# Six expert places in an arena shared with the mixer's buffers, layers and experts written out, and a next layer that begins by token tile

**Profile.** The page is one execution under the profiler, slowest core; times in us unless marked ns, Lnnn a source line. Parts: engine busy times, 40 slices in busy tenths (PEclk is TensorE's granted clock), DMA queues, the critical chain, the costliest instruction groups (busy, mean ns, idle before and its releaser), DMA issues.

```text
span 1463.6 us, 18136 instructions
## 1 busy us (share of the span) xinstructions
PE 1196.9 (82%) x6798; PEld 694.3 (47%) x6798; DVE 452.3 (31%) x1025; ACT 305.7 (21%) x879; POOL 236.3 (16%) x201
## 2 busy tenths in 40 slices
PE   4999978897959878788459999788789498888782
PEld 2555555563435444444235566456544254444441
DVE  2012157752152211112230211676511522111123
ACT  2011056671010000000020101466611100000001
POOL 1011003301003222221100110052200122212110
PEclk9999998898968999999879999999989699999996
DMA  8123200054037999999432150000721289999994
GB/s 256 51 84 99 43 1 1 1 210 164 8 136 244 383 392 393 390 385 392 183 105 86 47 137 2 0 1 2 289 85 63 98 294 393 393 387 394 386 360 187
DMA packets 83790, 275.48 MB, mean 188 GB/s; under 512 B 19967, under 2 KB 42495, under 8 KB 66060
## 3 DMA queue, kind: packets, MB, share of 16 engines
q1 hardware_dynamic: 71628, 251.21, 46.2%
q0 software_dynamic: 10944, 19.22, 4.1%
q10 hardware_dynamic: 1152, 4.19, 0.7%
HBM read 268.76 MB, written 23.11 MB: 199 GB/s over the span
## 4 chain that ended last, share of the span: by engine, by line
PE 61%; DMA 22%; DVE 7%; issue 4%; SPq 3%; ACT 2%; POOL 1%; ACTq 0%; POOLq 0%; another core or an unknown queue 0%; DVEq 0%
DMA big<-in_moe_w_up 20%; PE ps L578 20%; PE ps L775 9%; PE ps L728 8%; PE ps L644 4%; PE ps L787 4%; PE ps L677 3%; PE ps L536 3%; PE ps L662 3%; PE ps L767 2%; DMA big<-expert_out 1%; DVE big L1209 1%; SPq L443 1%; SPq L432 1%; PE ps L738 1%
## 5 line engine op out<-in xcount | busy, mean ns | idle before, releaser
L775 PE MATMUL ps<-big,hT 128*64 128x256 f32 x2048 | 281.4, 410 | 76.5 <-DMA big<-in_moe_w_up 74.5
L578 PE MATMUL ps<-big,hT 128*128 128x384 f32 (+1 forms) x896 | 290.6, 486 | 0.5 <-ACT cposT L853 0.5
L775 PEld LDWEIGHTS ps<-big,hT 128*64 128x64 f32 x2048 | 140.1, 143 | 188.7 <-issue 135.8
L578 PEld LDWEIGHTS ps<-big,hT 128*128 128x128 f32 x896 | 170.2, 191 | 114.9 <-issue 1.7
L853 ACT ACTIVATE big<-ps 128x256 f32<-128x256 f32 (+5 forms) x274 | 107.4, 438 | 296.3 <-PE ps L578 217.1
L853 ACT ACTIVATE hT<-ps 128x128 f32<-128x128 f32 x128 | 35.5, 278 | 536.4 <-PE ps L781 309.1
L1394 DVE TENSOR_TENSOR hT<-ps,g_ffn 128x512 f32<-128x512 f32 x66 | 45.6, 691 | 290.3 <-PE ps L767 290.3
L1519 POOL DMA_INDIRECT expert_out<-sq,to_row x64 | 65.2, 1019 | 396.6 <-DVE sq L1405 326.6
L1455 POOL TENSOR_TENSOR rs<-ss,neghalf 128x8 f32<-128x8 f32 (+6 forms) x20 | 41.8, 2090 | 540.4 <-DVE ss L1066 540.4
L787 PE MATMUL ps<-big,hT 128*64 128x512 f32 x512 | 121.1, 593 | 0.9 <-ACT hT L853 0.9
L728 PE MATMUL ps<-big,hT 128*128 128x512 f32 x256 | 110.3, 593 | 1.8 <-ACT hT L853 1.8
(11 more groups left out here) (218 smaller groups left out, 1094.7 us busy)
## 6 DMA issues: line engine op xcount, KB each, us to landing
big<-in_moe_w_gate SPq DMA_DIRECT2D x64, 1024.0 KB, 23.5
big<-in_moe_w_up SPq DMA_DIRECT2D x64, 1024.0 KB, 26.2
big<-in_moe_w_down SPq DMA_DIRECT2D x64, 1024.0 KB, 21.5
big<-in_w_in SPq DMA_DIRECT2D x12, 1536.0 KB, 7.0
big<-in_w_out SPq DMA_DIRECT2D x2, 4096.0 KB, 13.4
big<-expert_out SPq DMA_DIRECT2D x8, 1024.0 KB, 8.5
xo<-in_nsa_cmp_w SPq DMA_DIRECT2D x4, 1024.0 KB, 13.0
expert_in<-xo ACTq DMA_DIRECT2D x8, 512.0 KB, 12.4
```

The lines of the kernel that those rows point to most:

```text
L578: ins = mm(ps[:, t, 0:n], hTc[:, k, t * P:(t + 1) * P], win[c % 2][:, k, 0:n], start=k == 0, stop=k == KC - 1)
L775: ins = mm(ps[c * S:(c + 1) * S, 2 + s % 2, 0:FH].rearrange("p (g f) -> p g f", g=2), xeT[s % 2][:, k, :], ring_gu[s][:, :, k, c * P:(c + ...
```

**Old kernel.**

| what | before |
|---|---|
| median of 3 runs | 1467.88 us (1465.06 to 1468.0) |
| profiled execution, its own time | 1465.42 us |
| its span in the trace | 1463.6 us, mean granted TensorE clock 0.923 |
| PE busy / DVE / ACT / POOL | 1196.9 us (82%) / 452.3 / 305.7 / 236.3 |
| chain that ended last, by engine | PE 61%, DMA 22%, DVE 7%, issue 4% |
| the chain's largest lines | DMA of moe_w_up 20%, PE L578 (input projection) 20%, PE L775 (gate and up) 9%, PE L728 (output projection) 8% |
| PE L775 idle before it | 76.5 us, of which 74.5 waited for the DMA of moe_w_up |
| HBM read / written | 268.76 MB / 23.11 MB |

**Computes.**

```python
B, S, D = 1, 512, 1024; L = 2; 4 head groups of 256 channels; 32 experts, hidden 256, top 2
for l in range(L):
    h = rms_norm(x, attn_norm[l])
    x = x + mixer(h, ..., w_in[l], ..., w_out[l])     # proj = h @ w_in[l] (1024 x 2668), four attention groups, o @ w_out
    h = rms_norm(x, ffn_norm[l])
    x = x + hier_moe(h, ...)

def hier_moe(h, w_group, b_group, w_expert, b_expert, w_gate, w_up, w_down):
    ...                                               # group by argmax, two experts of its eight, weights top_w
    y = jnp.zeros_like(t)
    for e in range(MOE_EXPERTS):
        a = jax.nn.silu(t @ w_gate[e]) * (t @ w_up[e])    # 1024 x 256 each
        y = y + combine[:, e:e + 1] * (a @ w_down[e])     # 256 x 1024
    return y.reshape(B, S, D)
```

**Change tried.**

`xo`, `gn`, `gs` and `big` become parts of one arena of six places of 24 KB a partition. Expert weights pass through six places instead of four; places 2 and 3 lie on the output projection's weights, 4 on the end of the head buffers and the bias tables, 5 on the bias tables and `xo`. Experts 0, 1, 4, then 2, 3, then 5 are loaded ahead of the expert stage, as their places come free. Because the bias tables are overwritten, GpSimd loads them again in the second layer. The loops over layers and experts are written out, semaphores count on over both layers instead of being cleared, and the drains and the barrier are gone. The first two column chunks of the next layer's input weights are requested when four experts are still to run. At the head of a layer each tile is added up, normalised, transposed and projected on its own: TensorE transposes tile t, and then projects tile t-1. Waits on per-layer semaphores are rewritten as `at(name, n)` all through, which isn't shown where nothing else changes.

```diff
@@ -53,6 +53,7 @@
 NOVER = 2 * T // S - 1
 NTILE = NE + NOVER
 NSLOT = NTILE * S
+NRING, SLOT = 6, 3 * 1024 * FH // P
...
@@ -124,12 +125,15 @@
         ones = sb("ones", [P, P])
         neghalf = sb("neghalf", [P, 64])
         x = sb("x", [P, NT, D])
-        xo = sb("xo", [P, NT * D])
         hT = sb("hT", [P, NT * D])
-        big = sb("big", [P, NT * COLS + NSL * T])
+        arena = sb("arena", [P, NRING * SLOT])
         sq = sb("sq", [P, 3584])
-        gn = sb("gn", [P, 4, UN])
-        gs = sb("gs", [P, 4, US])
+        big = arena[:, 0:NT * COLS + NSL * T]
+        at_gn = NT * COLS + NSL * T
+        at_gs, at_xo = at_gn + 4 * UN, at_gn + 4 * UN + 4 * US
+        gn = arena[:, at_gn:at_gs].rearrange("p (h n) -> p h n", h=4)
+        gs = arena[:, at_gs:at_xo].rearrange("p (h n) -> p h n", h=4)
+        xo = arena[:, at_xo:at_xo + NT * D]
         relx = sb("relx", [BUCKETS + 1, 8])
         g_attn, g_out, g_ffn = sb("g_attn", [P, KC]), sb("g_out", [P, KC]), sb("g_ffn", [P, KC])
         g64 = sb("g64", [P, 6])
...
 
-        sg = hT[:, 3072:3072 + FH].rearrange("p (i f) -> p i f", i=2)
-        aT = hT[:, 3072 + FH:3072 + FH + 4 * S].rearrange("p (i c s) -> p i c s", i=2, c=2)
+        sg = sq[:, 2048:2048 + FH].rearrange("p (i f) -> p i f", i=2)
...
@@ -180,14 +184,13 @@
         vlat = sq[:, 0:NT * 256].rearrange("p (t c) -> p t c", t=NT)
         w1 = xo[:, :].rearrange("p (l f) -> p l f", l=CMP_L)
 
-        EW = 3 * KC * FH
-        w_o = big[:, EW:EW + KC * D].rearrange("p (k n) -> p k n", k=KC)
+        w_o = arena[:, 2 * SLOT:2 * SLOT + KC * D].rearrange("p (k n) -> p k n", k=KC)
         ring_g, ring_u, ring_d, ring_gu = [], [], [], []
-        for b in (0, EW + KC * D, 2 * EW + KC * D, EW):
-            ring_g.append(big[:, b:b + KC * FH].rearrange("p (k f) -> p k f", k=KC))
-            ring_gu.append(big[:, b:b + 2 * KC * FH].rearrange("p (g k f) -> p g k f", g=2, k=KC))
-            ring_u.append(big[:, b + KC * FH:b + 2 * KC * FH].rearrange("p (k f) -> p k f", k=KC))
-            ring_d.append(big[:, b + 2 * KC * FH:b + EW].rearrange("p (c n) -> p c n", c=2))
+        for b in range(0, NRING * SLOT, SLOT):
+            ring_g.append(arena[:, b:b + KC * FH].rearrange("p (k f) -> p k f", k=KC))
+            ring_gu.append(arena[:, b:b + 2 * KC * FH].rearrange("p (g k f) -> p g k f", g=2, k=KC))
+            ring_u.append(arena[:, b + KC * FH:b + 2 * KC * FH].rearrange("p (k f) -> p k f", k=KC))
+            ring_d.append(arena[:, b + 2 * KC * FH:b + SLOT].rearrange("p (c n) -> p c n", c=2))
         yg = [big[:, i * 2 * D:(i + 1) * 2 * D].rearrange("p (j d) -> p j d", j=2) for i in range(NT)]
         sqh = sq[:, 0:NT * WCH].rearrange("p (t c) -> p t c", t=NT)
 
...
-        xe = [b[0:S, i * D:(i + 1) * D] for b in (hT, xo) for i in range(2)]
+        xe = [b[0:S, i:i + D] for b, i in ((hT, 0), (hT, D), (hT, 3 * D), (sq, D))]
...
+        before = {}
+
+        def loads(e, l):
+
+            return l * len(range(e % NRING, NE, NRING)) + e // NRING + 1
         def after(ins, s, n=1):
...
-        def enter(eng, l):
-
-            eng.wait_ge(layer_open, l + 1)
-            eng.sem_inc(entered, 1)
...
+        def enter(l):
+
+            for n in per_layer:
+                before[n] = l * TOTAL[n]
+
+        def at(name, n):
+
+            return before[name] + n
...
-            with sp.Fori(0, L) as l:
+            for l in range(L):
...
-                sp.wait_ge(s_["pv"], upto(has_values, R_GRP_C, 1))
+                sp.wait_ge(s_["pv"], at("pv", upto(has_values, R_GRP_C, 1)))
                 load(w_o, a["w_out"][bass.ds(l, 1)].rearrange("o (p k) n -> p (o k) n", k=KC), "wout_in")
 
...
-                def ring(e, s):
+                def gate_up(e):
                     g, u = gate_up_of(e)
-                    load(ring_g[s], g, f"wg{s}")
-                    load(ring_u[s], u, f"wu{s}")
-                    load(ring_d[s], down_of(e), f"wd{s}")
-                ring(0, 0)
-                ring(1, 1)
-                sp.wait_ge(s_["pv"], upto(has_values, NRD - 1, 1))
-                ring(2, 2)
-                sp.wait_ge(s_["wo_mm"], 2 * NT)
-                ring(3, 3)
-                sp.wait_ge(s_["lg_mm"], 1)
-                sp.wait_ge(s_["slots_rdy"], 1)
-                with sp.If(l < L - 1):
-                    load_params(L - 1)
-                with sp.Fori(1, NE // 4) as i:
-                    for s in range(4):
-                        g, u = gate_up_of(4 * i + s)
-                        sp.wait_ge(s_["gu_mm"], 4 * i + s - 3)
-                        load(ring_g[s], g, f"wg{s}")
-                        load(ring_u[s], u, f"wu{s}")
-                        sp.wait_ge(s_["dn_mm"], 4 * i + s - 3)
-                        load(ring_d[s], down_of(4 * i + s), f"wd{s}")
-
-                sp.wait_ge(s_["dn_mm"], NE)
-                sp.wait_ge(s_["over_rdy"], 1)
+                    load(ring_g[e % NRING], g, f"wgu{e % NRING}")
+                    load(ring_u[e % NRING], u, f"wgu{e % NRING}")
+
+                def down(e):
+                    load(ring_d[e % NRING], down_of(e), f"wd{e % NRING}")
+                for e in (0, 1):
+                    gate_up(e)
+                    down(e)
+                sp.wait_ge(s_["oT_mm"], at("oT_mm", pairs_upto(NRD - 1)))
+                gate_up(4)
+                down(4)
+                sp.wait_ge(s_["wo_mm"], at("wo_mm", 2 * NT))
+                for e in (2, 3):
+                    gate_up(e)
+                    down(e)
+                sp.wait_ge(s_["lgT_mm"], at("lgT_mm", 2))
+                sp.wait_ge(s_["xn_out"], at("xn_out", 16 * NT))
+                gate_up(5)
+                down(5)
+                sp.wait_ge(s_["lg_mm"], at("lg_mm", 1))
+                sp.wait_ge(s_["slots_rdy"], at("slots_rdy", 1))
+                if l < L - 1:
+                    load_params(l + 1)
+                for e in range(NRING, NE):
+                    sp.wait_ge(s_["gu_mm"], at("gu_mm", e - NRING + 1))
+                    gate_up(e)
+                    sp.wait_ge(s_["dn_mm"], at("dn_mm", e - NRING + 1))
+                    down(e)
+                if l < L - 1:
+                    sp.wait_ge(s_["dn_mm"], at("dn_mm", NE - 4))
+                    sp.dma_start(win[0], win_rows(l + 1, 0)).then_inc(win0_pre, 16)
+                    sp.dma_start(win[1], win_rows(l + 1, 1)).then_inc(win1_pre, 16)
+
+                sp.wait_ge(s_["dn_mm"], at("dn_mm", NE))
+                sp.wait_ge(s_["over_rdy"], at("over_rdy", 1))
...
                 for t in range(NT):
                     load(yg[t], y_pairs[t], f"yg{t}")
-                with sp.If(l < L - 1):
-                    sp.wait_ge(s_["comb"], 2 * NT - 2)
-                    sp.dma_start(win[0], win_rows(L - 1, 0)).then_inc(win0_pre, 16)
-                    sp.dma_start(win[1], win_rows(L - 1, 1)).then_inc(win1_pre, 16)
-                with sp.If(l > L - 2):
+                if l < L - 1:
+                    sp.wait_ge(s_["xeT_ev"], at("xeT_ev", NE + 1))
+                else:
                     for t in range(NT):
-                        sp.wait_ge(s_["comb"], 2 * t + 2)
+                        sp.wait_ge(s_["comb"], at("comb", 2 * t + 2))
                         sp.dma_start(out[0, t * P:(t + 1) * P, :], x[:, t, :]).then_inc(out_done, 16)
-                after(sp.drain(), "sp_done")
-            sp.wait_ge(layer_open, L + 1)
             sp.wait_ge(out_done, 16 * NT)
...
-            with pe.Fori(0, L) as l:
-                enter(pe, l)
-
-                pe.wait_ge(s_["xn_rdy"], NT)
-                for k in range(KC):
-                    transposes([xoc[:, t, k::KC] for t in range(NT)], P, G_X[k % 2] + k // 2, k % 2, step=k // 2)
-                pe.wait_ge(s_["params"], 1)
+            for l in range(L):
+                enter(l)
+
+                def turn_tile(t, groups):
+                    for half, (tr, ev) in enumerate((("tr_dve", "ev_dve"), ("tr_act", "ev_act"))):
+                        done = groups[1 - half] + max(t - 1, 0)
+                        if done:
+                            pe.wait_ge(s_[ev], at(ev, done))
+                        for k in range(4):
+                            ins = nc.tensor.transpose(ps[:, 4 + 2 * (t % 2) + half, k * P:(k + 1) * P], xoc[:, t, 4 * half + k::KC], ident)
+                        after(ins, tr)
+
+                def project(c, t):
+                    c0, n = CHUNKS[c]
+                    if c:
+                        ev = ("pj_ev_act", "pj_ev_dve")[t % 2]
+                        pe.wait_ge(s_[ev], at(ev, 2 * (c - 1) + t // 2 + 1))
+                    for k in range(KC):
+                        ins = mm(ps[:, t, 0:n], hTc[:, k, t * P:(t + 1) * P], win[c % 2][:, k, 0:n], start=k == 0, stop=k == KC - 1)
+                    after(ins, "pj_mm")
+                for t in range(NT):
+                    pe.wait_ge(s_["xn_rdy"], at("xn_rdy", t + 1))
+                    turn_tile(t, G_X)
```

(232 more changed lines are left out.)

404 lines of the change are left out of this document (184 added, 220 removed).

**Forecast.** The prediction took weight traffic through full DMA engines to bound the expert stages. Savings of 36.4 (stages) + 7 (change of layers) + 2 (start) = 45 us gave 1423 us, 1408 to 1442 us in 8 of 10 cases.

**Effect.** New time over old: 0.9698, so faster.

| what | before | after |
|---|---|---|
| median | 1467.94 us (1465.06 to 1469.8, 4 runs) | 1424.47 us (1421.21 to 1428.12, 4 runs) |
| ratio, with its 95% interval | | 0.9698 [0.9676, 0.9719] |
| span in the trace | 1463.6 us | 1424.0 us |
| PE L775 / L819 (gate and up) waits for weights | 74.5 us | 49.5 us |
| instructions fetched (both instruction queues) | 0.85 MB | 1.12 MB |

What follows compares the result with a forecast made beforehand.

Steps and rivals of the forecast that it cites:

- The price of a load: Expert stages: two experts fewer in each layer's full-rate stream, at 9.09 us each, save 18.2 us a layer, 36.4 in all.
- That TensorE would stay hidden: Expert stages: TensorE's pace, 32 x 6.76 = 216 us, stays under 26 x 9.09 = 236 us, so the whole saving shows.
- The change of layers: Between the layers: tile order starts the first projection sooner, some 3 us of transposes fall between projections; about 7 us saved.
- the drains: Removed drains: counted inside the predicted savings, with no size of their own.
- the 18 it counted: Change of layers: first projection begins about 18 us after the first combining instruction, instead of 27.75 us.
- The first head: Kernel's start: the same tile order saves an estimated 2 us, since parameter loads still set the moment.
- The rival that fetching would make it slower: Expert stages: fetching written-out instructions through full DMA engines costs 64 us against 36 saved, 1496 us; slower given 0.04.

Runs made afterwards that it cites:

- five further kernels: Changed kernel with: only four experts loaded ahead, 1455.34 us; tiles in step, 1424.65; both, 1454.37; input weights requested late, 1425.49; tiles in step plus barrier, 1425.03.

**Why the prediction's total held, and where its steps did not.**

**The main cause.** The kernel is 43.5 us faster, 1424.47 us against 1467.94, and about 30 us of it come from one thing: six experts instead of four lie ready when an expert stage begins, so that 26 instead of 28 experts' weights per layer pass through DMA engines that are full (busy share 1.02, 386 to 391 GB/s, from 500 to 600 us). With experts 4 and 5 requested as late as before and all else of the change kept, the kernel took 1455.34 us, 30.9 us more, and the wait for weights before the gate and up matmuls went from 49.5 back to 74.9 us (74.5 before). The same edit on a kernel in which all four tiles begin a layer in step cost 29.7 us. The two loads themselves did not disappear; in layer 1 they are requested at 329.65 and 421.08 us, ahead of the first expert, in a part where the DMA engines had room (before, their share was 0.06 from 340 to 400 us and 0.01 from 420 to 440 us). The stretch that they moved into did not grow: 371.06 us before, 371.19 after.

**The price of a load: the mis-sized term.** The prediction took two experts a layer at 9.09 us each, 36.4 us. The expert stages became 16.05 and 16.04 us shorter, 32.1 us together or 8.0 us an expert, and between the runs with four and with six ahead they differed by 15.6 and 16.1 us, 7.9 us an expert. The 9.09 us were the period of an expert over one group of four; over the 20 experts between the waits that end at 527.78 and 705.81 us it is 8.90. More weighs that in this period the DMA engines also carry the expert's gathered and returned rows, which stay whichever way the weights come. The queue table of the kernel before, for 430 to 720 us, has both parts:

```profile
q1 hardware_dynamic: 20352, 88.45, 80.1%
q0 software_dynamic: 5200, 8.41, 9.1%
```

The weights' queue took 0.801 x 290 = 232 us for 88.45 MB, so 8.26 us for the 3.15 MB of an expert, and the rows' queue 26 us beside it. Such shares add up to 1.02 where the engines are full, which makes it an estimated 8.26 / 1.02 = 8.1 us, against the 8.0 and 7.9 measured.

**That TensorE would stay hidden** held in the main: its own pace was 6.76 us an expert before and after, and in layer 1 the last wait of the stage was for weights in both, 10 us ahead of the last copy (it ended at 705.81 us before, at 691.89 us after). In layer 2 the same holds after (1390.82 us), but before the last such wait ended at 1405.36 us, 33 us ahead of the last copy at 1438.41: from there on TensorE alone set the pace.

**The depth of the ring** was not an issue of the prediction, and had it been counted as a gain it would have been wrong: with six places but four experts ahead the stages took 271.6 and 268.2 us, before with four places 272.0 and 268.2 us. Here the DMA engines were full either way, and earlier requests gained nothing.

**The change of layers: near the size, for another reason.** The prediction gave 7 us to the tile order (a layer whose head, the adding up, normalising, transposing and projecting, runs tile by tile). The stretch became 9.7 us shorter (81.55 to 71.89 us), but with all four tiles in step it still took only 74.24 us, so the tile order brought 2.4 us (3.5 us in the pair of kernels with four experts ahead, 74.51 and 70.97 us). The other 7.3 us came without it, and 7.1 of them lie between the end of the combining and the first projection (17.2 us before, 10.1 in step), where the barrier and the return to the top of the loop had been. The prediction had put the drains inside its number and named no engine. Its working went wrong both ways: from the first combining instruction to the first projection passed 13.0 us instead of the 18 it counted, but the results to be combined began 1.5 us later (12.0 us after the last copy instead of 10.5), and behind the start of the first projection 3.6 us were lost, 1.9 in transposes and 1.7 because the first tile took 6.87 us instead of 5.16, with a granted clock of 0.76 (726.6 to 733.5 us).

Before, GpSimd passed the barrier at 739.4 us and then for 4.10 us issued nothing and waited for nothing, back at the top of the loop over layers, while the chain waited for its `pow`, without which no tile is normalised. With a barrier put back into the written-out kernel, though without the clearing of semaphores, this gap did not return, the stretch from combining to projection was 12.2 us, the change of layers grew by 0.9 us (74.24 to 75.18), and the time moved by 0.4 us, from 1424.65 to 1425.03. So the barrier as such was nearly free here. That the gap comes from the return in the loop is one reading of what is left when the barrier is ruled out. It was not tried alone, and a like gap at the kernel's end, below, comes without such a return.

**The first head: wrong sign.** The prediction estimated 2 us saved at the kernel's start. It lost 1.8 us (the third column chunk began at 74.48 us instead of 72.70). By tile, VectorE takes tile 0 out of PSUM, which needs the parameters that land at 24.8 us, ahead of normalising tile 1, and TensorE transposes tile 1 before its first projection. The first projection did begin 1.2 us earlier (28.22 us instead of 29.40), but 1.9 us of transposes and 1.0 us of a slower first tile (6.21 us instead of 5.16) then lay behind that point. In step, all 32 transposes run early, and the chunk began at 72.38 us. Gain at one head and loss at the other cancel: 1424.65 us in step, 1424.47 us by tile.

**Not in the prediction: the end.** From the last copy of an expert's results to the end of the kernel passed 25.19 us before and 23.40 us after (23.1 to 23.5 us in all five further kernels too). Before, the rows of the last expert were put back late: GpSimd began that put 3.0 us after the last copy, against 1.5 us in layer 1 of the same trace and in the kernel after. It had issued nothing from 1436.52 us on for 3.39 us, and so was late already with the put before it. Layer 2's last copies and puts in the kernel before, the chain between them, and layer 1's last put, whose copy was at 715.78 us:

```profile
1435.76 0.69 DVE L1405 COPY sq<-ps 128x512 f32<-128x512 f32 x1 [1.19 <-PE ps L787]
1438.41 0.69 DVE L1405 COPY sq<-ps 128x512 f32<-128x512 f32 x1 [1.96 <-PE ps L787]
...
1436.52 3.39 issue
1439.91 0.02 POOLq L1534
...
1440.12 0.98 POOL L1519 DMA_INDIRECT expert_out<-sq,to_row  x1 [8.73 <-issue]
1441.41 0.99 POOL L1519 DMA_INDIRECT expert_out<-sq,to_row  x1 [0.30 <-issue]
...
717.25 0.99 POOL L1519 DMA_INDIRECT expert_out<-sq,to_row  x1 [1.66 <-DVE sq L1405]
```

Only one trace of the kernel before exists, and in its layer 1 the last two puts both follow their copies by 1.5 us, so whether this gap is there in every run stays open, and so does its cause. The change also drops ScalarE's sum of squares for a third layer that doesn't exist, 1.06 us in the chain before; from the last combining instruction to the end it saved only 0.4 us (3.5 us before, 3.1 after).

**The rival that fetching would make it slower** did not come: 0.27 MB more instructions were fetched, and TensorE kept 6.76 us an expert where it had its weights.

**The sum.** Predicted: 36.4 + 7 + 2 = 45 us, measured 43.5. In the traces it is 32.1 (stages) + 9.7 (change of layers) - 1.8 (first head) + 1.8 (end) - 2.2 (the mixers, whose clock is told below) = 39.6 us; the profiled execution of the kernel after, 1425.81 us, is 1.3 us above its median, and that of the kernel before, 1465.42 us, 2.5 us below. That the total was close is partly luck: the stages were put 4.3 us too high and the first head 3.8 us, which the change of layers (2.7 us more than counted) and the end (1.8 us, not counted) made up for in part, and the distance between the medians is 3.9 us larger than that between the traces.

**What to carry to other kernels.**

When a stage is bound by a stream of loads at full rate, move loads into the idle time ahead of it; price each by the bytes of that stream alone (here 8.0 us an expert), not by the stage's period (9.09 us), which also holds traffic that stays. More buffers helped here by what was resident when the stage began, not by depth. Before an order change is credited with a gain at a boundary, read which engine issues nothing there and why: here a gap of 4.1 us on one engine at the top of a loop was larger than what the barrier cost (0.9 us of the stretch) or the tile order brought (2.4 to 3.5 us), and at the kernel's start the same order lost 1 to 2 us.

**What was not expected of the hardware.**

**A gap of 4.10 us on GpSimd behind the end of a loop pass.** In 738 to 744 us the kernel before has three packets on an instruction queue, two of them between 741 and 742 us, inside the gap, while the DMA engines are full with input weights; neither the gap nor such a packet is there at the same place of the kernel with a barrier and no loops. The Trainium skill, page "Runtime: NRT & Kernel Launch", section "Instruction fetch mechanics", says that a taken branch whose target lies outside the fetched window forces a DMA of the target's instructions before the engine goes on. The traces agree with it as far as they go; the table does not say which engine a packet is for. The queue table of the kernel before for that window:

```profile
q1 hardware_dynamic: 1476, 2.24, 105.4%
q14 instruction: 3, 0.02, 1.2%
```

Against it stands the gap of 3.39 us on the same engine at 1436.52 us: no packet of an instruction queue moved near it. All the queues that moved anything from 1430 to 1442 us:

```profile
q0 software_dynamic: 112, 0.27, 5.9%
q1 hardware_dynamic: 5, 0.02, 0.3%
```

So GpSimd can stand still for over 3 us without a fetch that the trace shows, and the cause of either gap is not shown.

**The same mixer takes 371 or 375 us.** From the third column chunk to the first gate matmul TensorE's work is the same in all of these kernels. Layer 2 took 374.9 us in the changed kernel and 371.2 us with the tiles in step, which differ in nothing there, and layer 1 took 375.0 us in the run with four ahead and 371.2 us in the changed kernel. The granted clock goes with it. Layer 2 of the changed kernel, from its third chunk:

```profile
773.50:873.50 100.00, 96.03 (x319) 58.25 (x318) 19.23 (x38) 11.00 (x23) 10.37 (x4) 0.98 0.32 83
...
973.50:1073.50 100.00, 87.47 (x570) 56.43 (x569) 43.91 (x124) 50.82 (x160) 9.24 (x4) 0.92 0.34 137
```

And with the tiles in step:

```profile
775.80:875.80 100.00, 96.03 (x323) 57.97 (x323) 19.23 (x38) 11.00 (x23) 10.37 (x4) 1.00 0.31 83
...
975.80:1075.80 100.00, 87.47 (x559) 55.38 (x558) 42.88 (x118) 48.87 (x152) 8.61 (x3) 0.94 0.34 137
```

The clock has two levels, 1.2 and 2.4 GHz, and 0.98 instead of 1.00 over 100 us is a short spell at the lower one. Both windows lie 0.02 lower in the changed kernel, and its stretch is 3.7 us longer. Such differences are as large as the effects of the tile order, so those could be read only from the stretch itself and not from the totals.
